# Reciprocals of the softmax sums: turned on TensorE and stored as eight rows of 512 bytes

**Profiler page.** One profiled execution on the slowest core, in us unless ns is written; L12 is line 12 of the kernel. 1 busy time (PEld: TensorE's weight loads), 2 busy tenths in 40 slices (PEclk: granted clock), 3 DMA queues, 4 the chain that ended last, 5 costly groups with the idle time before them and its releaser, 6 DMA issues.

```text
span 3458.1 us, 53037 instructions
## 1 busy us (share of the span) xinstructions
PE 3280.7 (95%) x20593; PEld 3125.8 (90%) x20593; DVE 1266.5 (37%) x2544; ACT 988.7 (29%) x1564; POOL 909.6 (26%) x471
## 2 busy tenths in 40 slices
PE   5999999999998999999999997888999999999998
PEld 3999999999988999998877897778999999999997
DVE  6322222222367244441222216665435222233225
ACT  3111111111253233233433317664122111111114
POOL 1222222222331111111011125665143222232223
PEclk7999999999999999999999999999999999999999
DMA  6322322221121221327777645564411111111111
GB/s 198 104 85 87 106 86 97 85 97 49 37 81 61 85 96 50 106 89 240 244 241 261 230 142 114 119 127 139 157 37 37 61 36 36 36 43 42 37 36 55
DMA packets 270714, 352.01 MB, mean 102 GB/s; under 512 B 56701, under 2 KB 206645, under 8 KB 270322
## 3 DMA queue, kind: packets, MB, share of 16 engines
q1 hardware_dynamic: 244146, 316.87, 29.9%
q10 hardware_dynamic: 26432, 33.18, 2.7%
HBM read 297.74 MB, written 48.07 MB: 100 GB/s over the span
## 4 chain that ended last, share of the span: by engine, by line
PE 82%; POOL 5%; DVE 4%; issue 3%; ACT 2%; DMA 1%; SPq 0%; ACTq 0%; POOLq 0%; DVEq 0%
PE psum L298 25%; PE psum L302 25%; PE psum L301 24%; PE psum L1778 2%; PE psum L481 1%; PE psum L1825 1%; POOL k_lo L2354 1%; POOL q_hl L2357 1%; PE psum L1419 1%; PE psum L1792 1%; POOL lw L2375 1%; DMA lw<-ou 1%; PE psum L488 1%; DVE acts_lo L859 1%; POOL vs L2368 0%
## 5 line engine op out<-in xcount | busy, mean ns | idle before, releaser
L298 PE MATMUL psum<-acts_hi,w_hi 128*128 128x384 f32 x4032 | 1393.8, 346 | 25.1 <-DVE past_rows L335 23.5
L301 PE MATMUL psum<-acts_lo,w_hi 128*128 128x384 f32 x4032 | 1358.5, 337 | 5.6 <-issue 5.6
L302 PE MATMUL psum<-acts_hi,w_lo 128*128 128x384 f32 x4032 | 1358.7, 337 | 0.0
L298 PEld LDWEIGHTS psum<-acts_hi,w_hi 128*128 128x128 f32 x4032 | 761.3, 189 | 62.6 <-issue 45.4
L288 POOL TENSOR_TENSOR w_lo<-w_raw,w_hi 128x2048 fp32r<-128x2048 f32 x106 | 489.3, 4623 | 1175.9 <-ACT w_hi L282 1175.9
L302 PEld LDWEIGHTS psum<-acts_hi,w_lo 128*128 128x128 f32 x4032 | 760.6, 189 | 5.9 <-issue 5.9
L301 PEld LDWEIGHTS psum<-acts_lo,w_hi 128*128 128x128 f32 x4032 | 761.6, 189 | 4.4 <-issue 0.9
L1142 DVE TENSOR_TENSOR u_f<-psum,gated 128x384 f32<-128x384 f32 x132 | 73.5, 557 | 1019.4 <-ACT gated L1038 1019.4
L1213 DVE SCALAR_TENSOR_TENSOR x<-psum,mods,x 128x384 f32<-128x384 f32 (+1 forms) x552 | 314.5, 570 | 183.7 <-PE psum L302 183.7
L1093 POOL TENSOR_TENSOR u_lo<-u_f,u_hi 128x384 fp32r<-128x384 f32 x132 | 134.6, 1020 | 935.5 <-ACT u_hi L1043 935.5
L282 ACT ACTIVATE w_hi<-w_raw 128x2048 fp32r<-128x2048 f32 x106 | 200.4, 1909 | 569.2 <-PE psum L298 531.6
(11 more groups left out here) (262 smaller groups left out, 2989.3 us busy)
## 6 DMA issues: line engine op xcount, KB each, us to landing
w_raw<-in_ffn_w SPq DMA_DIRECT2D x66, 1024.0 KB, 5.3
kc<-in_cache_k SPq DMA_DIRECT2D x32, 1024.0 KB, 6.8
vc<-in_cache_v SPq DMA_DIRECT2D x16, 2048.0 KB, 7.8
w_raw<-in_w_ada SPq DMA_DIRECT2D x28, 1024.0 KB, 5.0
w_raw<-in_w_in SPq DMA_DIRECT2D x28, 1024.0 KB, 5.3
sp<-sample_bias SPq DMA_DIRECT2D x128, 65.0 KB, 2.5
ada_w<-in_w_ada SPq DMA_DIRECT2D x4, 2048.0 KB, 15.3
w_raw<-in_w_ada_f SPq DMA_DIRECT2D x8, 1024.0 KB, 5.6
```

The lines of the kernel that those rows point to most:

```text
L298: pass1 = eng.matmul(out, whi, ahi, start=first, stop=False)
L301: eng.matmul(out, whi, alo, start=False, stop=False)
L302: return eng.matmul(out, wlo, ahi, start=False, stop=last)
```

**Starting point.**

| | before |
|---|---|
| time, median of 3 runs | 3457.6 us (3457.07 to 3459.56) |
| profiled execution: time | 3460.38 us |
| profiled execution: span | 3458.1 us |
| TensorE busy | 3280.7 us (95%) |
| VectorE busy | 1266.5 us (37%) |
| ScalarE busy | 988.7 us (29%) |
| GpSimd busy | 909.6 us (26%) |
| DMA packets, whole program | 270714, of them 56701 under 512 B |
| prompt attention, 2088 to 2380 us | TensorE busy 234.49 of 292.00 us |

**Computes.**

```python
def fox_prompt(q, k, v, logf):
    s_len = q.shape[1]
    ft = jnp.swapaxes(jnp.cumsum(logf, axis=1), 1, 2)
    scale = HEAD_DIM ** -0.5
    outs = []
    for blk in range(s_len // Q_BLOCK):          # Q_BLOCK = 128
        q0, q1 = blk * Q_BLOCK, (blk + 1) * Q_BLOCK
        s = jnp.einsum('bqhd,bkhd->bhqk', q[:, q0:q1], k[:, :q1]).astype(jnp.float32) * scale
        s = s + ft[:, :, q0:q1, None] - ft[:, :, None, :q1]
        mask = jnp.arange(q1)[None, :] <= jnp.arange(q0, q1)[:, None]
        p = jax.nn.softmax(jnp.where(mask, s, -jnp.inf), axis=-1)
        outs.append(jnp.einsum('bhqk,bkhd->bqhd', p.astype(v.dtype), v[:, :q1]))
    return jnp.concatenate(outs, axis=1)
```

**Change tried.** The reciprocals of a head, 128 partitions by 8, are turned by one transpose on TensorE into 8 rows of 128 (in columns 384 to 512 of the PSUM bank that the same step's turned probabilities use, where they leave these free), copied by VectorE to a new tile `rec_rows`, and stored from there. The store now waits for that copy. The order of the DMAs in the queue stays; VectorE's reciprocal no longer waits for the store before it, the copy does. The turn stands in step 2 of the next pair for the second head, and in step 10 of the same pair for the first; the last head's comes after its last product. The gap tile is 128 columns smaller, so that the other tiles keep their places.

```diff
@@ tiles
     srec = sb(patf, "srec", [128, 2, 8])
-
-    before = 16 * TP + 2 * 8 * HD + 3 * 16
+    rec_rows = sb(patf, "rec_rows", [8, 128])
+
+    before = 16 * TP + 2 * 8 * HD + 3 * 16 + 128
@@ att_sync
         def store_inverse(i, hh):
             hd = i * 2 + hh
-            eng.wait_ge(sem("pa_rec"), hd + 1 + 2)
-            eng.dma_start(rec_dram[ds(hd, 1), :].rearrange("o (q p) -> p (o q)", p=128), srec[:, hh, :], allow_slow_non_contiguous=True).then_inc(sem("rec_stored"), 16)
+            eng.wait_ge(sem("rec_moved"), hd + 1)
+            eng.dma_start(rec_dram[ds(hd, 1), :].rearrange("o (q p) -> q (o p)", p=128), rec_rows[:]).then_inc(sem("rec_stored"), 16)
@@ att_tensor
-        def turn(i, k):
+        def turn(i, k, first):
             eng.wait_ge(sem("pa_exp"), i * 16 + k + 1)
             for n, (e, k0, k1) in enumerate(units_of(i, k)):
                 eng.wait_ge(sem("pa_l"), e - 1 + 2)
+                if k == 10 or (k == 2 and not first):
+                    eng.wait_ge(sem("pa_rec"), i * 2 + k // 10 + 2)
+                    eng.transpose(ps[bank_of(k, n)][0:8, 384:512], srec[:, 1 - k // 10, :], ident[:])
                 for kb in range(k0, k1):
...
         values(PAIRS - 1, QUARTERS - 1, True)
+        eng.wait_ge(sem("pa_rec"), 2 * PAIRS + 2)
+        eng.wait_ge(sem("pa_l"), PAIRS * 2 * HEAD_UNITS + 2)
+        eng.transpose(ps[4][0:8, 384:512], srec[:, 1, :], ident[:]).then_inc(sem("last_rec_turned"), 1)
@@ att_vector
+        def rec_out(hd, bank):
+            eng.wait_ge(sem("rec_stored"), hd * 16 + 32)
+            eng.tensor_copy(rec_rows[:], bank[0:8, 384:512]).then_inc(sem("rec_moved"), 1)
+
         def lows(i, k, first):
             qi, q = k % 8, k // 2
             for n, (e, k0, k1) in enumerate(units_of(i, k)):
                 eng.wait_ge(sem("pa_h"), e + 1)
                 if not (first and q < 2):
                     eng.wait_ge(sem("pa_vl"), i * 8 + q - 1)
+                if k == 10 or (k == 2 and not first):
+                    rec_out(i * 2 + k // 10 - 1, ps[bank_of(k, n)])
...
         def inverse(i, hh):
             hd = i * 2 + hh
             eng.wait_ge(sem("pa_exp"), i * 16 + 8 * hh + 8)
-            eng.wait_ge(sem("rec_stored"), hd * 16 - 16 + 32)
             eng.reciprocal(srec[:, hh, :], ssum[:, hh, :]).then_inc(sem("pa_rec"), 1)
...
         inverse(last, 1)
+        eng.wait_ge(sem("last_rec_turned"), 1)
+        rec_out(2 * PAIRS - 1, ps[4])
@@ merge_tensor, first block
+                        if at == 4:
+                            eng.wait_ge(sem("rec_moved"), 2 * PAIRS)
```

More of the change, by code:

```diff
@@ L2278, in body @@
                     scores(i + 1, k + 2 - STEPS)
-                turn(i, k)
+                turn(i, k, first)
                 if k >= 2:
```

**Forecast.** Prompt attention was taken as bound by a loop over heads in which TensorE waits for GpSimd's split and GpSimd for the moved output. 3457.6 - 2.5 + 0.3 gave about 3455 us, range 3446 to 3461.

**Effect.** Run time stayed within half a per cent, down by 0.33%.

The changed kernel took 3448.98 us (median of 11 runs, 3442.6 to 3453.01), the kernel before in the same runs 3459.56 us (3453.4 to 3465.74): a ratio of 0.9967, 95% interval 0.9958 to 0.9977, faster by 10.6 us. The profiled execution has a span of 3448.1 us, 10.0 us less than before.

What follows compares the result with a forecast made beforehand.

Steps and rivals of the forecast that it cites:

- the 2.2 us of the sum: Whole kernel: 3457.6 us, less 2.5 us gained in prompt attention, plus 0.3 us behind the last head, about 3455 us.
- What sets attention is a loop in which GpSimd waits for the moved output: Prompt attention's loop over heads: TensorE waits 25.1 us for GpSimd's split, GpSimd 90.2 us for the moved output half.
- The store's packets are cheap; where they overlap the move, the loop gets up to 1 us shorter; 2 to 3 us in all: Old reciprocal stores: 0.5 to 1 us engine time each; removing overlap with the move saves 0 to 7 us, likeliest 2 to 3.
- where nothing waits for it: Prompt attention: the other old store of each pair of heads, outside the move's stretch, was taken to delay nothing.
- that wait off the path: After the last head: the wait for the last store goes, but ends nothing, as TensorE is busy in that stretch.
- The turn and the copy are absorbed: Each head: transpose and VectorE copy, 0.7 us at most, fit in TensorE's mean 1.9 us wait; 0.3 us remains at the end.
- The later moment of the store costs nothing: DMA queue: the store leaves two steps later, ahead of key and query loads, which wait for GpSimd's still later split.
- The way to a slower kernel, through VectorE's chain: Copy ahead of VectorE's subtraction: 0.6 us a head, up to 10 us, 3467 us; slower by over 0.2% had 0.12.

**Why the prediction missed the gain.**

The prediction was 3455 us, range 3446 to 3461, and named "within 0.2%" as the likeliest, at 0.60; "faster by over 0.2%" had 0.28. The time, 3448.98 us, lies in the range, but the kernel before took 3459.56 us in the same runs, so the gain was 10.6 us, 0.33%, nearly five times the 2.2 us of the sum (2.5 us gained, 0.3 us lost). That the range holds the time is luck as far as the reason goes: it was drawn for another effect.

**Main cause of the result.** The old store wrote a head's 1,024 reciprocals to DRAM in pieces of 4 bytes. Loads from DRAM that begin 5 us behind these pieces start slowly. In the place followed in both traces the loads of the next keys and queries are issued 8.6 us after the store. Behind the old store their stream is up only 3.6 us after their issue; behind the new one, 8 rows of 512 bytes, it is up within 2 us. The move of half of the output is queued behind these loads. GpSimd adds it up before it splits the next queries, and this sum starts 1.2 to 2.3 us sooner after the issue of the move, in seven heads. Four edits on another chip show that the 4-byte pieces are the cause; there the kernel before took 3476.51 us, and the effect is larger, some 26 us in place of 10.6. Stored as 128 pieces of 32 bytes at the old place, without the turn, the kernel took 3449.99 us. The changed kernel with an extra store of 4-byte pieces to DRAM took 3475.27 us, so the gain was gone (ratio 0.9996 to the kernel before, interval 0.9987 to 1.0005). With the same pieces sent to SBUF it took 3450.0 us, and the gain stayed (0.9926, 0.9913 to 0.994). With the 4-byte store to DRAM in place of the new store in the changed kernel it took 3499.81 us.

**"What sets attention is a loop in which GpSimd waits for the moved output": right.** Three starts in a row of the split of queries show the loop (timeline of GpSimd). Before:

```profile
2199.83 2.37 POOL L2357 TENSOR_TENSOR q_hl<-qf,q_hl 64x1024 fp32r<-64x1024 f32 x1
...
2218.76 2.38 POOL L2357 TENSOR_TENSOR q_hl<-qf,q_hl 64x1024 fp32r<-64x1024 f32 x1
...
2239.13 2.35 POOL L2357 TENSOR_TENSOR q_hl<-qf,q_hl 64x1024 fp32r<-64x1024 f32 x1
```

After:

```profile
2194.35 2.34 POOL L2364 TENSOR_TENSOR q_hl<-qf,q_hl 64x1024 fp32r<-64x1024 f32 x1
...
2212.03 2.39 POOL L2364 TENSOR_TENSOR q_hl<-qf,q_hl 64x1024 fp32r<-64x1024 f32 x1
...
2232.40 2.34 POOL L2364 TENSOR_TENSOR q_hl<-qf,q_hl 64x1024 fp32r<-64x1024 f32 x1
```

The head in which the move is queued behind the loads shrinks from 18.93 to 17.68 us, about the 1.2 us by which the sum comes sooner; the other, in which GpSimd's own work on the pair leads, is 20.37 us in both. Seven heads shrink so, by 1.2 to 2.3 us each, 12.4 us in all. At the last split the changed kernel is 12.0 us ahead and at the last reciprocals 10.9 us; why 1.1 us is lost between them, no run isolates.

**"The store's packets are cheap; where they overlap the move, the loop gets up to 1 us shorter; 2 to 3 us in all": the step that failed.** The mechanism was wrong, and with it the size. The engine time of the packets was taken as the store's cost, 0.5 to 1 us, and the store *inside* the move's stretch as the one that matters. That packets are cheap is right: sent to SBUF, they cost nothing that shows. But the cost came after the packets, and only where they went to DRAM: 1.2 to 2.3 us a head. The store that mattered was the one issued 8.6 us ahead of the loads, in the heads that shrank; the prediction had set it aside as lying "where nothing waits for it". No run moves or takes away one of the two stores alone, so this division between them is read from the traces. The trace of the kernel before had a sign of it. The last store is issued at 2382.02 and the load that waits for it only at 2391.99, though its packets were through in two microseconds. The prediction called that wait off the path, which it is. It did not ask what held the store's end back for 8 us, nor look at ScalarE's 17.4 us of waits for queries.

On small pieces the Trainium skill ("DMA: Bandwidth & Descriptors", Specifications) states that below 512 bytes the DMA does a read-modify-write. The 4-byte store fits that, but 128 pieces of 32 bytes, also below 512, gave the full gain. So lying below 512 bytes is not what costs here; whether the 1,024 pieces or their 4 bytes do, no run tells apart. The same page ("Why small descriptors are slow (HBM only)") states that transfers between SBUF tiles do not suffer the penalty of small descriptors. The times go the same way, 3450.0 us with the pieces sent to SBUF against 3475.27 to DRAM, though what was lost here was lost in the loads behind the store.

**"The turn and the copy are absorbed": right.** They took 0.27 us and 0.28 us a head. The kernel before with 32-byte pieces and no turn, 3449.99 us, and the changed kernel with the extra pieces to SBUF, 3450.0 us, are the same on one chip.

**"The later moment of the store costs nothing": right for the new store only.** The loads still waited for GpSimd's split, not for the store. With 4-byte pieces at the later moment the kernel took 3499.81 us, 23.3 us more than the kernel before. In the place followed there the loads come 6.7 us after the store and not 8.6, and the heads of both kinds are longer; that the shorter distance is the reason is argued, not shown.

**The way to a slower kernel, through VectorE's chain: did not happen.** TensorE waits 19.5 us for VectorE's subtraction in place of 10.0, but its waits for ScalarE fall from 20.9 to 1.4 us. Most of VectorE's growth does not come from the copy: with 32-byte pieces and neither turn nor copy, TensorE waits 16.9 us for VectorE and 1.8 us for ScalarE.

**What to carry to other kernels.**

A store's cost is not its packets' time. Compare its issue with the moment when whoever waits for it goes on: where that is 10 us for 4 KB, look at which DRAM loads are issued in those 10 us, and at who waits for them. A store of many 4-byte pieces may need no turn on TensorE: pieces of 32 bytes at the old place, 3449.99 us, were as fast as a transpose, a copy and 512-byte rows (3450.0 us, with the extra pieces to SBUF). That run left the load as it was, so each query got another's reciprocal. A load that brings the order back, and what it costs, was not run.

**What the runs showed of the hardware that was not expected.**

After 1,024 writes of 4 bytes to DRAM, a load issued 6.7 us after the store sent out its first packets and then none for two microseconds. A load issued 8.6 us after the store took 3.6 us to come up, in place of at most 2. The last old store shows the length of it: timeline and windows of the kernel before, where TensorE is in the merge and the queue waits for the store.

```profile
2382.02 0.38 SPq L2184 DMA_DIRECT2D prompt_inverse<-srec  x1
2384.80 0.48 SPq L2199 DMA_DIRECT2D lw<-ou  x1
2391.99 0.47 SPq L2192 DMA_DIRECT2D rb<-prompt_inverse  x1
...
2392.21 1.22 DVE L2375 TENSOR_TENSOR lw<-ou,lw 64x1024 f32<-64x1024 f32 x1 [7.48 <-DMA lw<-ou]
...
2386.00:2387.00 1.00, 1.00 (x8) 1.00 (x7) 0.00 (x0) 0.00 (x0) 0.00 (x0) 1.00 0.94 197
```

The same move in the kernel after:

```profile
2374.70 0.48 SPq L2200 DMA_DIRECT2D lw<-ou  x1
...
2377.91 1.22 DVE L2382 TENSOR_TENSOR lw<-ou,lw 64x1024 f32<-64x1024 f32 x1 [3.28 <-DMA lw<-ou]
...
2376.00:2377.00 1.00, 1.00 (x8) 1.00 (x7) 0.00 (x0) 0.00 (x0) 0.00 (x0) 1.00 1.13 197
```

The move `lw` goes from SBUF to SBUF and does not touch DRAM. Behind the old store its data start as fast as behind the new one: 197 GB/s in the window that begins 1.2 us after its issue, and 1.3 us after it in the kernel after. Yet it lands 7.4 us after its issue and not 3.2, within 0.3 us of the store itself. The wait for this last move was 7.5 us before and 3.3 us after; on the other chip it was 9.1 us with the extra 4-byte store to DRAM and 3.3 us with the same pieces sent to SBUF. So the 4-byte stores did two things to what came behind them: they slowed the start of loads from DRAM, and they held back the landing of a move from SBUF to SBUF. How much either gives to the 10.6 us is open.

The effect seems to differ by chip: the kernel before took 3459.56 us on one and 3476.51 us on the other, while the kernels without 4-byte pieces to DRAM took 3448.98 us on the one and 3450 us on the other (different kernels, though). What holds the loads and the landing back, DRAM or the DMA engines' writes to it, and whether the number of pieces, their size or their lying close together decides, was not isolated.
